# Last products of an MLP in two parts by tokens: two thirds first, then the last third, with the first part's norm and stores beside it

**Profiler page.** How to read it: one execution, slowest core, us unless ns; L and a number is a source line. 1 busy time by engine, 2 the same in 40 slices (tenths; PEclk the granted TensorE clock), 3 DMA queues, 4 the chain that set the end, 5 groups by cost and what they waited for, 6 DMA issues and landing times.

```text
span 2602.9 us, 40835 instructions; the slowest of 8 cores (2575.6 to 2602.9 us)
## 1 busy us (share of the span) xinstructions
PE 2396.4 (92%) x16176; PEld 1505.8 (58%) x16176; DVE 1117.6 (43%) x2243; ACT 901.9 (35%) x1285; POOL 358.9 (14%) x638
## 2 busy tenths in 40 slices
PE   6989898898898688999989999999999999999994
PEld 3556555565565354555556566666666666666662
DVE  3512654645635755666652066323213321331255
ACT  4433553535636664545563323110010011001132
POOL 1021221122212121212120000000000000000000
PEclk9999999999999899999999999999999999999997
DMA  8213434333333236877646565444444444444433
GB/s 228 76 32 57 77 72 70 60 64 73 60 78 63 53 65 150 184 181 172 138 124 170 94 134 112 70 70 73 73 73 68 71 74 73 70 70 72 74 57 137
DMA packets 160875, 241.46 MB, mean 93 GB/s; under 512 B 33808, under 2 KB 108304, under 8 KB 160688
## 3 DMA queue, kind: packets, MB, share of 16 engines
q0 software_dynamic: 38448, 131.71, 30.9%
q1 hardware_dynamic: 121088, 102.69, 14.4%
q10 hardware_dynamic: 1152, 4.46, 0.4%
HBM read 333.47 MB, written 37.05 MB: 142 GB/s over the span
## 4 chain that ended last, share of the span: by engine, by line
PE 76%; DVE 8%; DMA 6%; ACT 5%; issue 3%; SPq 1%; DVEq 0%; ACTq 0%
PE ps L564 25%; PE ps L1733 18%; PE ps L1715 18%; PE ps L1702 5%; DMA arena<-ac_dram 4%; PE ps L584 4%; PE ps L541 2%; DVE arena L1235 1%; DVE arena L1184 1%; DVE arena L1346 1%; PE ps L598 1%; DMA arena<-xp 1%; DVE arena L1222 1%; ACT arena L1001 1%; SPq L1568 1%
## 5 line engine op out<-in xcount | busy, mean ns | idle before, releaser
L564 PE MATMUL ps<-arena 128*128 128x364 bf16 (+4 forms) x6048 | 1001.8, 323 | 15.4 <-DVE arena L1097 6.6
L564 PEld LDWEIGHTS ps<-arena 128*128 128x128 bf16 (+1 forms) x6048 | 590.7, 100 | 363.7 <-issue 38.7
L1715 PE MATMUL ps<-arena 128*128 128x364 bf16 (+1 forms) x3072 | 475.6, 317 | 0.0
L1733 PE MATMUL ps<-arena 128*128 128x364 bf16 (+1 forms) x3072 | 475.1, 317 | 0.0
L1715 PEld LDWEIGHTS ps<-arena 128*128 128x128 bf16 x3072 | 299.9, 98 | 175.1 <-issue 0.6
L1733 PEld LDWEIGHTS ps<-arena 128*128 128x128 bf16 x3072 | 300.0, 98 | 174.5
L1764 ACT ACTIVATE arena<-ps 128x728 f32<-128x728 f32 (+1 forms) x128 | 72.8, 621 | 753.0 <-PE ps L1715 753.0
L1815 DVE TENSOR_TENSOR arena<-arena 128x1088 bf16<-128x1088 f32 x64 | 82.7, 1292 | 379.0 <-ACT arena L1764 379.0
L1437 POOL TENSOR_SCALAR arena<-arena 128x128 bf16<-128x128 bf16 x304 | 197.5, 665 | 84.5 <-PE ps L584 82.2
L1831 DVE TENSOR_TENSOR arena<-ps,arena 128x728 f32<-128x728 f32 (+1 forms) x128 | 86.8, 720 | 270.2 <-PE ps L1733 270.2
L584 PE MATMUL ps<-arena 128*128 128x364 bf16 (+3 forms) x912 | 148.3, 312 | 2.7 <-ACT arena L831 2.5
(11 more groups left out here) (203 smaller groups left out, 2075.8 us busy)
## 6 DMA issues: line engine op xcount, KB each, us to landing
arena<-w_in POOLq DMA_DIRECT2D x72, 512.0 KB, 6.2
arena<-w_up POOLq DMA_DIRECT2D x64, 512.0 KB, 5.4
arena<-w_down POOLq DMA_DIRECT2D x64, 512.0 KB, 5.1
arena<-ac_dram SPq DMA_DIRECT2D x32, 512.0 KB, 7.0
s_ssd<-arena SPq DMA_DIRECT2D x16, 1024.0 KB, 7.6
arena<-w_out POOLq DMA_DIRECT2D x32, 512.0 KB, 6.8
arena<-xm SPq DMA_DIRECT2D x12, 728.0 KB, 10.2
arena<-xr SPq DMA_DIRECT2D x16, 544.0 KB, 4.9
```

The lines of the kernel that those rows point to most:

```text
L564: i = e.matmul(out, lhsT=wt[:, kc, :], rhs=xn[:, kc, c0:c0 + n], start=kc == 0, stop=kc == 15)
L1715: m = e.matmul(bks[:, ti, 0:nt], lhsT=sl[:, kc, :], rhs=hpT[:, kc, t0:t0 + nt], start=kc == 0, stop=kc == 15)
L1733: m = e.matmul(bks[:, ti, 0:nt], lhsT=sl[:, jc, :], rhs=hbuf[:, jc, t0:t0 + nt], start=jc == 0, stop=jc == 15)
```

**Timings so far.**

| what | before |
|---|---|
| time, median of 2 runs | 2613.77 us (2609.12 to 2618.42) |
| profiled execution, own time | 2604.46 us |
| its span (slowest core, core 6) | 2602.9 us |
| spans of the 8 cores | 2575.6 to 2602.9 us |
| mean granted TensorE clock by core | 0.967 to 0.973 |
| TensorE busy | 2396.4 us, 92% |
| VectorE busy | 1117.6 us, 43% |
| ScalarE busy | 901.9 us, 35% |

**Task.**

```python
# after the mixer: x = x + mix
hp = rmsnorm(xp, g_mlp[l])
xp = xp + jnp.square(jax.nn.relu(hp @ w_up[l])) @ w_down[l]     # 2048 -> 8192 -> 2048
...
y_prompt = rmsnorm(xp, g_final)[:, N_META:]
y_sample = rmsnorm(xs, g_final)
```

**Change tried.** The last chunk's down products (c = 3) are done in two parts: first all 16 rows for tokens 0 to 727, then all 16 rows for tokens 728 to 1087. The 16 weight slabs stay on chip for both parts: six in the ring, eight over `hpT`, whose data was last read by the last up product, and two over the two `rl` buffers. Squares, sums, reciprocal root, scale and store are done for each part; those of the first part are placed among the rows of the second on each engine. The buffers for squares (`sqf`) are two instead of one.

```diff
-NSQ = 1
+NSQ = 2
...
+        PARTS = [(0, 2 * TW, [(0, TW), (TW, TW)]), (2 * TW, NU - 2 * TW, [(2 * TW, NU - 2 * TW)])]
...
+        w_end = [hp_flat[:, 2048 * i:2048 * i + 2048] for i in range(8)] + [t[:, 0:1024].bitcast(BF16) for t in rl]
...
     s6_pe:
-                for f in range(16):
+                for f in range(16 if c < 3 else 0):
...
-            w.wait_ge(*emptied(R_FIN - 2))
-            w.wait_ge(DV, "acc2", 15)
-            for ti, (t0, nt) in enumerate(TT):
-                m = e.matmul(tri(R_FIN)[:, ti, 0:nt], lhsT=ones_f, rhs=acc[:, t0:t0 + nt], start=True, stop=True)
-            m.then_inc(*PE.ev("fin"))
+            for part in range(2):
+                for f in range(16):
+                    r = (R_END if part else r_dn(3, 0)) + f
+                    sl, loaded = end_slab(f)
+                    w.wait_ge(*emptied(r - 2))
+                    w.wait_ge(*loaded)
+                    for jc in range(16):
+                        if f == 0:
+                            w.wait_ge(DV, "hb", 3, jc)
+                        for ti in (2,) if part else (0, 1):
+                            t0, nt = TT[ti]
+                            m = e.matmul(tri(r)[:, ti, 0:nt], lhsT=sl[:, jc, :], rhs=hbuf[:, jc, t0:t0 + nt], start=jc == 0, stop=jc == 15)
+                    m.then_inc(*PE.ev("end", part, f))
+                    if part and f == 3:
+                        pe_final_sums(e, w, 0)
+            pe_final_sums(e, w, 1)
...
     s6_act:
+            for part in range(2):
+                for f in range(16):
+                    act_final_row(e, w, part, f)
+                    if part and f == 4:
+                        act_final_rstd(e, w, 0)
+            act_final_rstd(e, w, 1)
...
     s6_dve, second part:
+            for f in range(16):
+                w.wait_ge(PE, "end", 1, f)
+                if f >= 2:
+                    w.wait_ge(DV, "y3", 1, f - 2)
+                e.tensor_tensor(out=yt6[f % 2][:, t0:NU], in0=tri(R_END + f)[:, 2, 0:n], in1=rstd2[:, t0:NU], op=MUL).then_inc(*DV.ev("ytB", f))
+                w.wait_ge(DV, "ytB", f)
+                e.tensor_tensor(out=ybuf[:, f, t0:NU], in0=ybuf[:, f, t0:NU], in1=yt6[f % 2][:, t0:NU], op=ADD).then_inc(*DV.ev("y3", 1, f))
+                if f:
+                    dve_final_adds(e, w, 1, f - 1)
+                while f >= 5 and rows < (16 * (f - 4)) // 11:
+                    dve_final_scale(e, w, 0, rows)
+                    rows += 1
+            dve_final_adds(e, w, 1, 15)
+            for f in range(rows, 16):
+                dve_final_scale(e, w, 0, f)
+            for f in range(16):
+                dve_final_scale(e, w, 1, f)
...
+        def dve_final_scale(e, w, part, f):
+            t0, n, pieces = PARTS[part]
+            w.wait_ge(AC, "frstd", part)
+            e.tensor_tensor(out=ybuf[:, f, t0:t0 + n], in0=ybuf[:, f, t0:t0 + n], in1=rstdL[:, t0:t0 + n], op=MUL).then_inc(*DV.ev("out", part, f))
...
     s6_pool:
+            for f in range(6, 16):
+                if f < 14:
+                    w.wait_ge(PE, "up", 3, 15)
+                else:
+                    w.wait_ge(DV, "hb", 3, 15)
+                place, loaded = end_slab(f)
+                e.dma_start(out=place, in_=w_down[3, f // 2, :, 2048 * (f % 2):2048 * (f % 2) + 2048].rearrange("p (k n) -> p k n", k=16)).then_inc(*WE_IN[f - 6].ev("we", f))
...
+        def s6_store(e, w, q, part, f):
+            t0, n, pieces = PARTS[part]
+            w.wait_ge(DV, "out", part, f)
+            e.dma_start(out=y_out[f, :, t0:t0 + n], in_=ybuf[:, f, t0:t0 + n]).then_inc(*Y_OUT[q].ev("y", part, f))
...
     s6_sp (all of part 0, the even rows of part 1; ScalarE stores the odd rows of part 1):
+            for f in range(16):
+                s6_store(e, w, 0, 0, f)
             for f in range(0, 16, 2):
-                s6_store(e, w, f)
+                s6_store(e, w, 0, 1, f)
```

More of the change, by code:

```diff
@@ L243, in build @@
         PH_OUT = sem("p_ssd_stored", 16)
+        WE_IN = sem_ring("last_w_loaded", 10)
         US_IN = sem_ring("u_ssd_loaded", 4)
@@ L1650, in two_and_one, with end_slab @@
             return [(dst[:, 0:2 * TW].rearrange("p (b t) -> p b t", b=2), bks[:, 0:2, 0:TW]), (dst[:, 2 * TW:NU], bks[:, 2, 0:NU - 2 * TW])]
+        PARTS = [(0, 2 * TW, [(0, TW), (TW, TW)]), (2 * TW, NU - 2 * TW, [(2 * TW, NU - 2 * TW)])]
+        PIECES = [(part, f, x) for part in range(2) for f in range(1, 16) for x in range(2 - part)]
+        PIECE_NO = {p: i for i, p in enumerate(PIECES)}
+        hp_flat = hpT.rearrange("p c t -> p (c t)")
+        w_end = [hp_flat[:, 2048 * i:2048 * i + 2048] for i in range(8)] + [t[:, 0:1024].bitcast(BF16) for t in rl]
+        def end_slab(f):
+            if f < 6:
+                return wsl[slab_place(128 + f)], (W_IN[slab_place(128 + f)], "w", 128 + f)
+            return w_end[f - 6].rearrange("p (k n) -> p k n", k=16), (WE_IN[f - 6], "we", f)
         def r_out(f):
@@ L1660, in r_dn @@
             return 21 + 32 * c + 16 + f
-        R_FIN = 21 + 128
+        R_END = 21 + 128
         def emptied(r):
@@ L1671, in emptied @@
                 return DV, "yt", r - 5
-            if r == R_FIN:
-                return AC, "fln"
+            if r >= R_END:
+                return DV, "ytB", r - R_END
             c, x = (r - 21) // 32, (r - 21) % 32
@@ L1735, in s6_pe, with pe_final_sums @@
                     PE.at["w_used", k] = PE.at["dn", c, f]
-            w.wait_ge(*emptied(R_FIN - 2))
-            w.wait_ge(DV, "acc2", 15)
-            for ti, (t0, nt) in enumerate(TT):
-                m = e.matmul(tri(R_FIN)[:, ti, 0:nt], lhsT=ones_f, rhs=acc[:, t0:t0 + nt], start=True, stop=True)
-            m.then_inc(*PE.ev("fin"))
+            for part in range(2):
[14 more added lines that the diff above has]
+            pe_final_sums(e, w, 1)
+        def pe_final_sums(e, w, part):
+            if part:
+                w.wait_ge(AC, "fln", 0)
+            w.wait_ge(DV, "fadd", part, 15, 1 - part)
+            for b, (t0, nt) in enumerate(PARTS[part][2]):
+                m = e.matmul(ps_all[:, 6 + b, 0:nt], lhsT=ones_f, rhs=acc[:, t0:t0 + nt], start=True, stop=True)
+            m.then_inc(*PE.ev("fin", part))
         def s6_act(e, w):
@@ L1766, in s6_act @@
             w.wait_ge(PE, "ms", 2)
[L1767 to L1776, removed]
@@ L1777, in s6_act, with act_final_row @@
-            m.then_inc(*AC.ev("fln"))
-            w.wait_ge(AC, "fln")
-            e.activation(out=rl[0], in_=rl[0], func=AF.Exp, scale=-0.5).then_inc(*AC.ev("frstd"))
+            for part in range(2):
[4 more added lines that the diff above has]
+            act_final_rstd(e, w, 1)
+        def act_final_row(e, w, part, f):
+            t0, n, pieces = PARTS[part]
+            w.wait_ge(DV, "y3", part, f)
+            if f == 0:
+                w.wait_ge(DV, "ms", 2)
+                e.activation(out=acc[:, t0:t0 + n], in_=ybuf[:, 0, t0:t0 + n], func=AF.Square).then_inc(*AC.ev("sq2", part, 0))
+            else:
+                for x, (c0, m) in enumerate(pieces):
+                    k = PIECE_NO[part, f, x]
+                    if k >= NSQ:
+                        w.wait_ge(DV, "fadd", *PIECES[k - NSQ])
+                    e.activation(out=sqf[k % NSQ][:, 0:m], in_=ybuf[:, f, c0:c0 + m], func=AF.Square).then_inc(*AC.ev("sq2", part, f, x))
+            w.wait_ge(AC, "sq2", *((part, f, 1 - part) if f else (part, 0)))
+            e.activation(out=ybuf[:, f, t0:t0 + n], in_=ybuf[:, f, t0:t0 + n], func=AF.Identity, scale=cols[:, C_GFIN + f:C_GFIN + f + 1]).then_inc(*AC.ev("yg", part, f))
@@ new lines, in act_final_rstd @@
+        def act_final_rstd(e, w, part):
+            t0, n, pieces = PARTS[part]
+            r = rstdL[:, t0:t0 + n]
+            w.wait_ge(PE, "fin", part)
+            if part:
+                i = e.activation(out=r, in_=ps_all[:, 6, 0:n], func=AF.Ln, bias=epsc[:, 0:1], scale=1.0 / D)
+            else:
+                i = e.activation(out=r.rearrange("p (b t) -> p b t", b=2), in_=ps_all[:, 6:8, 0:TW], func=AF.Ln, bias=epsc[:, 0:1], scale=1.0 / D)
+            i.then_inc(*AC.ev("fln", part))
+            w.wait_ge(AC, "fln", part)
+            e.activation(out=r, in_=r, func=AF.Exp, scale=-0.5).then_inc(*AC.ev("frstd", part))
@@ L1828, in s6_dve @@
                         w.wait_ge(DV, "y", (n - 2) // 16, (n - 2) % 16)
-                    r2 = rstd2
                     for (tv, bk), (rv, _) in zip(two_and_one(yt6[n % 2], tri(r_dn(c, f))), two_and_one(rstd2, tri(0))):
@@ L1836, in s6_dve @@
                     e.tensor_tensor(out=ybuf[:, f, :], in0=ybuf[:, f, :], in1=yt6[n % 2], op=ADD).then_inc(*DV.ev("y", c, f))
[L1837 to L1840, removed]
             for f in range(16):
-                e.tensor_tensor(out=ybuf[:, f, :], in0=ybuf[:, f, :], in1=rl[0], op=MUL).then_inc(*DV.ev("out", f))
+                w.wait_ge(PE, "end", 0, f)
@@ new lines, in s6_dve @@
```

(51 more changed lines are left out.)

**Estimate beforehand.** TensorE was taken to set the pace during the last products, VectorE and stores the 40.1 us after them. Cutting that to 20.2 (8.7 + 7.2 + 4.3) gave 2613.8 - 20 = 2594 us, range 2584 to 2604.

**Effect.** Run time went down by 0.6%.

The changed kernel takes 2592.63 us, the median of 29 runs, against 2609.37 us for 28 runs of the kernel before. The ratio is 0.994, with a 95% interval of 0.9918 to 0.9961, so it is 10 to 21 us faster (0.0039 and 0.0082 of 2609.37). The profiled execution took 2578.81 us, on its slowest core, core 4, with a span of 2577.4 us. In some executions of either kernel the cores of one die show a lower granted clock and the time is some per cent longer; the medians count them, the ratios leave them out, and an experiment with too few others has no ratio and is judged by its trace.

What follows compares the result with a forecast made beforehand.

Steps and rivals of the forecast that it cites:

- TensorE keeps its 118.6 us for the last products: Last w_down stage: all 768 matmuls and their weight loads are kept, so TensorE's time stays 118.6 us.
- Ten weight loads let go together arrive ahead of need: Last w_down weights: each slab is fetched once, DMA engines 0.42 busy at one load per row, so ten loads arrive early.
- A row of the last third costs VectorE 2.7 us against TensorE's 2.47, and it falls 2.6 us behind: Last third's products: VectorE needs about 1.5 us per row plus 1.2 for earlier scaling; the lag builds over eleven rows.
- The tail: 8.7 us to the last scales, 7.2 of scaling, 4.3 to the end, 20.2 in all: After the last product: 8.7 us of lag, leftover scales and norm, sixteen 360-column scales 7.2, last stores 4.3; 20.2 against 40.1.
- so 20 us less: Whole kernel: 20.2 us after the last product instead of 40.1, taking 2613.8 to 2594 us.
- the 1.3 us of sums over the partitions: Last products: about 1.3 us of sums is added inside TensorE's stream.
- 40.1 us taken for the tail before: Kernel before, after the last product: 15.1 us of norm, 19.3 of scaling, 5.7 until the stores are in.
- The stores are as much a limit as VectorE: Kernel before, after the last product: DMA engines are 0.97 busy at 388 GB/s, so stores limit as much as VectorE.
- The way it could have ended slower: Last third: VectorE rows 3.5 us, TensorE waiting about 1 us in each, 1440-byte stores at half rate; about 2618 us, chance 0.01.

**Why the prediction came out right, and which step missed.**

The main cause of the gain is that what followed the last product, the tail, was cut from 40.1 to 43.2 us (by core) to 19.9 on all of them, while TensorE's own stretch of last products grew from 118.6 to 120.4 us. Two things made it, of about equal size. One is hiding the norm: with the products split and all scales and stores still behind them, the last products and the tail together fell from 159.9 to 149.6 us (medians of eight cores). The other is moving the first part's scales and stores beside the last third's products, which took the two on to 140.3 us. Of these 9.3 us, 2.9 came with the scales alone, and 6.4 when the stores followed.

- *TensorE keeps its 118.6 us for the last products.* Right but for two small terms: 1.22 us of sums that now stand among the products, and one wait of 0.48 us for VectorE. But the end of the new kernel is no longer TensorE's: over the last 10.4 us of products the chain of waits runs through VectorE.
- *Ten weight loads let go together arrive ahead of need.* Right, with less room than thought. Their median landing went to 14.1 us and the longest to 32.4, against a median of 5.1 in the kernel before, and the DMA engines were 0.94 busy from 2444 to 2477 us. TensorE waited for none.
- *A row of the last third costs VectorE 2.7 us against TensorE's 2.47, and it falls 2.6 us behind.* Right. Two successive rows took 2.35 and 3.18 us, 2.77 on average, and the lag at the last row was 2.2 us.
- *The tail: 8.7 us to the last scales, 7.2 of scaling, 4.3 to the end, 20.2 in all.* Right. It measured 8.9, 7.2 and 3.8, 19.9 in all.
- *"so 20 us less".* This is the step that missed. The subtraction 40.1 - 20.2 left out the 1.3 us of sums over the partitions that the same text had listed as added to TensorE's stream; they measured 1.22. By its own terms the forecast was 18.6 us, and between the slowest core before and the slowest after, last products and tail shrank by 18.5. The timed ratio gives 15.7 us (0.006 of 2609.37), with 20 near the edge of its interval.
- *40.1 us taken for the tail before.* It was the shortest of eight. The slowest core by span was not the one with the longest tail; the tails before ran to 43.2 us, with a median of 41.3, so last products and tail shrank by 19.6 us in the median. This error of 1.2 us and the 1.3 us left out cancel: that 20 came so near to 19.6 is luck. So is part of the nearness of 2594 to the measured 2592.63. The medians are 16.7 us apart, 3.3 less than forecast, and the 28 runs of the kernel before have a median 4.4 us below the 2613.8, of two runs, that the forecast started from.
- *The stores are as much a limit as VectorE.* Right, and in the kernel before they were what ended last, on every core. With each store cut to a third the tail of the kernel before fell to 36.7 to 37.1 us, with VectorE's work unchanged. With only the first part's stores held back in the new kernel, the tail rose from 19.9 to 26.3 us (median), with VectorE done at the same point.
- *The way it could have ended slower: rows of 3.5 us on VectorE that stall TensorE at each, and short lines stored at half the rate.* The rows took 2.77 us and the stall came once. The 1440-byte lines did store more slowly, at some 343 GB/s where the long ones went at up to about 405, but not at half the rate.

The gain was also not the second square buffer: on the kernel before alone it gave a ratio of 1.0009 [0.9983, 1.0034], though it started the sums 2.9 us sooner. There the stores took back part of it. In the new kernel the same buffer saves 2.5 us: with one buffer alone VectorE came late to the second part's first row, and TensorE waited 2.2 us for it.

**What to carry to other kernels.**

When a norm needs every product of a token before anything can be scaled or stored, split the last products by tokens and keep the weights on chip. Even with no work moved beside the products, the scaling of the first part hides the second part's norm, and that was half of the gain here. Then move the stores, and not just the engine's work, beside the products, because a tail full of stores ends by their rate: here, with VectorE done at the same point, it was 6.4 us longer. When such a change is forecast, count the terms added to the engine that stays critical in the same sum as those taken away, and take the tail of every core, not that of the one with the longest span.

**What the runs showed of the hardware.**

The rate of the stores is not one number. In the kernel before, the DMA engines are 0.9 busy or more in nearly the whole stretch of stores, but move different amounts. The answers on the DMA of core 0 (2556 to 2599.5 us), core 7 (2545.7 to 2586.3 us), core 2 (2541 to 2582.6 us) and core 3 (2549.4 to 2591 us), GB/s in 40 slices of about 1.05 us:

```profile
GB/s 0 0 0 0 0 0 0 0 0 0 0 0 0 0 0 0 348 408 396 408 400 364 340 364 336 352 340 356 348 340 356 344 336 348 352 376 412 412 152 4
...
GB/s 0 0 0 0 0 0 0 0 0 0 0 0 0 0 0 0 0 386 399 399 407 403 407 403 412 403 412 407 403 416 403 407 416 399 407 403 407 403 279 0
...
GB/s 0 0 0 0 0 0 0 0 0 0 0 0 0 0 0 0 201 406 418 406 406 398 406 414 402 402 418 410 402 398 381 347 339 356 364 352 360 343 243 0
...
GB/s 0 0 0 0 0 0 0 0 0 0 0 0 0 0 0 0 0 398 402 406 414 389 368 364 360 352 335 339 343 356 364 414 410 431 427 410 431 423 410 25
```

Core 0 runs at about 405 GB/s, then for some 15 us at about 350, then at 412 again; core 7 runs at about 405 throughout. Their tails are 43.2 and 40.6 us. The tails of cores 0 and 1, 2 and 3, 4 and 5, 6 and 7 are within 0.9 us of each other in each kernel's profile. The traces say more of these pairs. Core 2 is slow for its last 8 us and core 3 for 9 us in the middle, and core 3 goes back to over 410 GB/s at about 2582 us, where core 2 ends (2582.6), if the two spans are taken to start together. Likewise core 0 speeds up at about 2595 us, and core 1 ends at 2595.8. The times thus fit two cores that store at once and slow each other down. It is not shown: no run held the cores of a pair apart, and on this reckoning the slow rate sets in some 5 us after the second core has begun to store. The Trainium skill, page "HBM Reference", section "Specifications (TRN2)", states that two cores share a memory domain and that each gets about 358 GB/s when both stream, and one alone well above that. The 335 to 368 GB/s in the slow stretches and about 405 beside them agree with it.

In the new kernel the last thirds of the rows, in lines of 1440 bytes, stored at about 343 GB/s on all eight cores. Core 4, 2557.4 to 2577.4 us:

```profile
GB/s 344 402 431 315 0 0 215 402 128 0 0 326 396 425 344 0 0 0 0 0 23 346 337 354 334 349 343 349 343 340 349 334 346 340 354 334 349 343 35 0
```

The pairs alone don't explain it. Core 0 stores these rows in its last 10 us, up to 2555.8 us, and on the same reckoning core 1 has ended by then (2543.0), yet core 0 goes no faster. Whether it was the shorter line is open.

TensorE's clock sets what the sums over partitions cost. Windows of the four fp32 matmuls placed among the products of the new kernel, and of the six behind the last product in the kernel before (busy us and count of PE, PEld, DVE, ACT, POOL, then granted clock, DMA share, GB/s):

```profile
2526.35:2527.57 1.22, 1.22 (x6) 0.61 (x6) 1.01 (x3) 0.12 (x1) 0.00 (x0) 1.00 0.00 0
...
2571.53:2575.20 3.67, 3.65 (x6) 1.82 (x6) 0.00 (x0) 0.25 (x1) 0.00 (x0) 0.56 0.00 0
```

The first window holds the edges of two products too. The four sums took 1.22 us at a granted clock of 1.00, or 0.31 us each. The six took 3.67 us, 0.61 each, after 8.8 us of idleness and at a granted clock of 0.56. The Trainium skill, page "TensorE: Matmul & The Clock Gate", section "What's actually happening", gives 1.2 GHz for the engine after idling and 2.4 when busy, and the two times stand in that ratio. A lower clock came once in the middle of the products too: with one square buffer all eight cores waited 2.2 us at the same place, on two of them, cores 0 and 2, the granted clock was 0.69 and 0.67 in the 4 us behind it, and their last products and tail took 1.6 us longer than the others'.
